# Narrow expert blocks that split half of each unsplit weight piece, a first weight piece taken by k tile, and a gather moved between two half turns

**Profile.** One profiled execution on the slowest core, in us unless ns is written; L12 is line 12 of the kernel. 1 busy time (PEld: TensorE's weight loads), 2 busy tenths in 40 slices (PEclk: granted clock), 3 DMA queues, 4 the chain that ended last, 5 costly groups with the idle time before them and its releaser, 6 DMA issues.

```text
span 1332.6 us, 17566 instructions
## 1 busy us (share of the span) xinstructions
PE 1292.8 (97%) x6490; PEld 1037.4 (78%) x6494; DVE 1065.3 (80%) x943; ACT 852.1 (64%) x748; POOL 6.7 (1%) x43
## 2 busy tenths in 40 slices
PE   6999999999999999999999999999999999999996
PEld 5989999987877887667888766788876678887664
DVE  5777555577749997889988788899879899887886
ACT  5355444453447766778767677776767787676774
POOL 0001000000000000000000000000000000000000
PEclk9999999999989999999999999999999999999999
DMA  9657555563079998999999899999989999998991
GB/s 328 219 165 243 186 184 187 187 204 126 1 262 393 387 357 314 395 394 393 394 393 388 321 394 395 392 394 393 370 318 394 396 391 394 393 387 314 393 392 52
DMA packets 194222, 419.18 MB, mean 315 GB/s; under 512 B 8544, under 2 KB 40800, under 8 KB 194144
## 3 DMA queue, kind: packets, MB, share of 16 engines
q1 hardware_dynamic: 193136, 415.83, 85.1%
q10 hardware_dynamic: 1008, 2.24, 0.5%
HBM read 416.99 MB, written 1.05 MB: 314 GB/s over the span
## 4 chain that ended last, share of the span: by engine, by line
PE 92%; DVE 5%; issue 1%; ACT 1%; DMA 0%; DVEq 0%; ACTq 0%
PE bank L1405 56%; PE bank L1753 20%; PE bank L1770 6%; DVE low L1041 2%; PE bank L1826 2%; PE bank L1784 1%; PE bank L1745 1%; PE bank L1450 1%; PE bank L1622 1%; PE bank L1832 1%; PE bank L1833 1%; PE bank L1729 1%; DVE low L842 1%; PE bank L1643 0%; PE bank L1414 0%
## 5 line engine op out<-in xcount | busy, mean ns | idle before, releaser
L1041 DVE TENSOR_TENSOR low<-ring,w_hi 128x2048 fp32r<-128x2048 f32 x312 | 702.1, 2286 | 75.8 <-ACT w_hi L646 74.9
L646 ACT CAST w_hi<-ring 128x2048 fp32r<-128x2048 f32 x312 | 586.6, 1910 | 109.3 <-PE bank L1405 95.1
L1405 PE MATMUL bank<-w_hi,gT_hi 128*128 128x512 f32 x448 | 179.2, 400 | 0.0
L1405 PE MATMUL bank<-low,gT_hi 128*128 128x512 f32 x448 | 176.6, 394 | 0.0
L1405 PE MATMUL bank<-w_hi,gT_lo 128*128 128x512 f32 x448 | 176.6, 394 | 0.0
L842 DVE TENSOR_TENSOR low<-ring,w_hi 128x2048 fp32r<-128x2048 f32 x56 | 127.0, 2286 | 18.8 <-ACT w_hi L553 18.6
L1753 PE MATMUL bank<-w_hi,gT_hi 128*128 128x512 f32 x352 | 140.9, 400 | 0.0
L1753 PE MATMUL bank<-low,gT_hi 128*128 128x512 f32 x352 | 138.7, 394 | 0.0
L1405 PE MATMUL bank<-xT_hi,w_hi 128*128 128x256 f32 x448 | 125.7, 281 | 0.0
L1405 PE MATMUL bank<-xT_hi,low 128*128 128x256 f32 x448 | 125.5, 280 | 0.0
L1405 PE MATMUL bank<-xT_lo,w_hi 128*128 128x256 f32 x448 | 125.4, 280 | 0.0
(11 more groups left out here) (269 smaller groups left out, 1753.1 us busy)
## 6 DMA issues: line engine op xcount, KB each, us to landing
ring<-in_od_exp_wg SPq DMA_DIRECT2D x112, 1024.0 KB, 9.7
ring<-in_od_exp_wu SPq DMA_DIRECT2D x112, 1024.0 KB, 10.9
ring<-in_od_exp_wd SPq DMA_DIRECT2D x112, 1024.0 KB, 10.7
ring<-in_ev_ffn_wg SPq DMA_DIRECT2D x11, 1024.0 KB, 5.3
ring<-in_ev_ffn_wu SPq DMA_DIRECT2D x11, 1024.0 KB, 5.2
ring<-in_ev_ffn_wd SPq DMA_DIRECT2D x11, 1024.0 KB, 4.9
ring<-in_ev_w_in SPq DMA_DIRECT2D x10, 1024.0 KB, 10.4
ring<-in_od_w_qkv SPq DMA_DIRECT2D x5, 1024.0 KB, 5.1
```

Of the source, the lines that this page charges most:

```text
L646: nc.scalar.copy(w_hi[:, (FRONT + i) % SPLITS, :], ring[q % RING][:]).then_inc(hi_ready, 1)
L1041: nc.vector.tensor_tensor(low[q % RING][:], ring[q % RING][:], w_hi[:, (FRONT + i) % SPLITS, :].bitcast(F32), ALU.subtract).then_inc(lo_re ...
L1405: ins = mm(dst, fixed, moving, start=start and i == 0, stop=stop and i == 2)
```

**Timings so far.**

| what | value |
|---|---|
| time, median of 3 runs | 1335.14 us (1333.31 to 1335.16) |
| the profiled execution, its own time | 1334.32 us |
| span of the profiled execution | 1332.6 us |
| mean granted TensorE clock | 0.993 |
| PE, DVE, ACT busy | 1292.8, 1065.3, 852.1 us (97%, 80%, 64%) |
| share of PE in the chain that ended last | 92% |
| low part of an expert piece, DVE, 128x2048 | 2286 ns, 312 times |
| cast of an expert piece, ACT, 128x2048 | 1910 ns, 312 times |
| bytes in flight during the experts | 390 to 397 GB/s where the queue is full, 285 to 313 GB/s in four stretches of 25 us at a wide block's end |
| `gT_whole` cast, start of the first and of the last narrow block | 518.2 and 1213.8 us |
| DVE's waits in 510 to 630 us, the first narrow block | 7.7 us for the fold products, 7.1 us for casts |

**Task.**

```python
h = h + conv_gmlp_mixer(rms_norm(h, ev_norm1_g), ev_w_in, ...)    # w_in 1024 x 2560
h = h + swiglu(rms_norm(h, ev_norm2_g), wg, wu, wd)               # 1024 x 2816
h = h + swa_sink_attention(rms_norm(h, od_norm1_g), positions, ...)
h = h + moe_swiglu(rms_norm(h, od_norm2_g), router_w, wg, wu, wd) # 8 experts, 1024 x 3584
return rms_norm(h, final_norm_g)
# one expert, on the rows of the tokens routed to it
y = (silu(xb @ wg[e]) * (xb @ wu[e])) @ wd[e]
```

**Modification.** Three parts. First, the pieces in `WHOLE` are now cast and subtracted for their first two k tiles (1024 of 2048 columns) and multiplied like split pieces there; only k tiles 2 and 3 are multiplied raw. Each of the 42 pieces of a narrow block so takes a slot of `w_hi`. Second, at the end of a narrow block the third early low part of the next block comes after the low part of the last hidden tile. Third, at the two ends of the front: V0 comes in four loads, each cast, subtracted and multiplied by itself, with the norm of tile 1 put between them; and the gather of tile 0 comes before the last turn and routing product, with the experts' counts in a bank and a group of products of their own, after the ranks.

```diff
-SPLIT_AT = {False: tuple(range(EP)), True: tuple(q for q in range(EP) if q not in WHOLE)}
-
-assert len(SPLIT_AT[True]) % SPLITS == 0 and max(WHOLE) < EP - SPLITS
+SPLIT_KT = 2
+
+
+def split_columns(narrow, q):
+
+    return SPLIT_KT * N if narrow and q in WHOLE else PIECE
...
+                for k in range(4):
+                    sp.dma_start(v_part(ring_a[V0], k), rows(ev_w_in[0], k, 1, 3 * CONV + GM, GM)).then_inc(
+                        landed_v[k] if k < 3 else landed[V0], 16)
+                continue
...
+        def v_hi(k):
+
+            act.wait_ge(landed_v[k] if k < 3 else landed[V0], 16)
+            nc.scalar.copy(hi(V0, 4)[:, k:k + 1, :], v_part(ring_a[V0], k)).then_inc(v_hi_ready if k < 3 else hi_ready, 1)
+
         norm_square(0)
-        turned_hi(0, 0, NORM_BANKS)
-        split_hi(V0)
+        for k in range(2):
+            v_hi(k)
+        turned_hi(0, 0, NORM_BANKS, (0,))
+        for k in range(2, 4):
+            v_hi(k)
+        at[0] = V0 + 1
         norm_square(1)
+        turned_hi(0, 0, NORM_BANKS, (1,))
         split_hi(V0 + 1)
...
         def expert_hi(b, q, narrow=False):
-            i = SPLIT_AT[narrow].index(q)
-            before = SPLIT_AT[narrow][i - SPLITS] if i >= SPLITS else i - SPLITS
+            c = slice(0, split_columns(narrow, q))
             act.wait_ge(landed[q % RING], land_count(b, q))
-            act.wait_ge(piece_used, count(b, EP, FRONT + before + 1))
-            nc.scalar.copy(w_hi[:, (FRONT + i) % SPLITS, :], ring[q % RING][:]).then_inc(hi_ready, 1)
+            act.wait_ge(piece_used, count(b, EP, FRONT + q - SPLITS + 1))
+            nc.scalar.copy(w_hi[:, (FRONT + q) % SPLITS, c], ring[q % RING][:, c]).then_inc(hi_ready, 1)
 
         def expert_his(b, q0, q1, narrow=False):
-            for q in SPLIT_AT[narrow]:
-                if q0 <= q < q1:
-                    expert_hi(b, q, narrow)
+            for q in range(q0, q1):
+                expert_hi(b, q, narrow)
...
+        def v_lo(k):
+
+            if k < 3:
+                dve.wait_ge(v_hi_ready, k + 1)
+            else:
+                dve.wait_ge(hi_ready, V0 + 1)
+            nc.vector.tensor_tensor(v_part(low_a[V0], k), v_part(ring_a[V0], k), hi(V0, 4)[:, k:k + 1, :].bitcast(F32),
+                                    ALU.subtract).then_inc(v_lo_ready if k < 3 else lo_ready, 1)
+
         norm_scale(0)
-        turned_lo(0, 0, NORM_BANKS)
-        split_lo(V0)
+        v_lo(0)
+        turned_lo(0, 0, NORM_BANKS, (0,))
+        for k in range(1, 4):
+            v_lo(k)
+        at[0] = V0 + 1
         norm_scale(1)
+        turned_lo(0, 0, NORM_BANKS, (1,))
+        turned_lo(0, 1, NORM_BANKS, (0,))
         split_lo(V0 + 1)
-        turned_lo(0, 1, NORM_BANKS)
+        turned_lo(0, 1, NORM_BANKS, (1,))
         split_lo(U0)
...
-            i = SPLIT_AT[narrow].index(q)
-            dve.wait_ge(hi_ready, split_count(b, narrow, i + 1))
-            nc.vector.tensor_tensor(low[q % RING][:], ring[q % RING][:],
-                                    w_hi[:, (FRONT + i) % SPLITS, :].bitcast(F32), ALU.subtract).then_inc(lo_ready, 1)
+            c = slice(0, split_columns(narrow, q))
+            dve.wait_ge(hi_ready, split_count(b, q + 1))
+            nc.vector.tensor_tensor(low[q % RING][:, c], ring[q % RING][:, c],
+                                    w_hi[:, (FRONT + q) % SPLITS, c].bitcast(F32), ALU.subtract).then_inc(lo_ready, 1)
...
+        dve.wait_ge(counted, 1)
+        then(nc.vector.tensor_copy(count_e[:], bank[5][:, NE:2 * NE]))
         expert_los((None, 0, 0), 3, 4)
...
+            early = EARLY - 1 if narrow else EARLY
             if follows is not None:
-                expert_los(later(b), 0, EARLY, follows == "narrow")
+                expert_los(later(b), 0, early, follows == "narrow")
             hidden_lo(b, EU - 1, narrow)
             if follows is not None:
+                expert_los(later(b), early, EARLY, follows == "narrow")
                 gathered_lo(later(b), follows == "narrow")
                 expert_los(later(b), EARLY, AHEAD, follows == "narrow")
...
-        pe.wait_ge(xT_lo_ready, 2)
-        for i in range(2):
-            tokens_product(V0 + i, 4 * i, 4, N, (6, 7), tiles=(0,))
-            if i == 0:
-                norm_turn(0, 1)
+        pe.wait_ge(xT_lo_ready, 1)
+        for k in range(4):
+            if k < 3:
+                pe.wait_ge(v_lo_ready, k + 1)
+            else:
+                pe.wait_ge(lo_ready, V0 + 1)
+            mm3(bank[6][:], True, (hi(V0, 4)[:, k, :], lo(V0, 4)[:, k, :]), (xT_hi[:, k, 0:P], xT_lo[:, k, 0:P]), k == 0, False)
+        norm_turn(0, 1)
+        pe.wait_ge(xT_lo_ready, 3)
+        tokens_product(V0, 0, 4, N, (6, 7), tiles=(1,))
+        tokens_product(V0 + 1, 4, 4, N, (6, 7), tiles=(0,))
         pe.wait_ge(xT_lo_ready, 4)
-        for i in range(2):
-            tokens_product(V0 + i, 4 * i, 4, N, (6, 7), tiles=(1,))
+        tokens_product(V0 + 1, 4, 4, N, (6, 7), tiles=(1,))
         pe.wait_ge(pool_spw, 1)
...
+        def gather_tile(a):
+
+            pe.wait_ge(xs_ready, a + 1)
+            pe.wait_ge(pick_ready, a + 1)
+            for k in range(KT):
+                ins = mm(bank[2 + k // 4][:, P * (k % 4):P * (k % 4) + P], xn[:, a, P * k:P * k + P], pick[:, a, :],
+                         start=a == 0 and k % 4 == 0, stop=a == TT - 1 and k % 4 == 3, skip_group_check=True)
+                if a == TT - 1 and k % 4 == 3:
+                    ins.then_inc(gathered, 1)
...
         route(1, 0)
+        gather_tile(0)
         turn_tokens(1, 1)
         route(1, 1)
 
-        def gather_tile(a):
-
-            pe.wait_ge(xs_ready, a + 1)
-            pe.wait_ge(pick_ready, a + 1)
-            for k in range(KT):
-                ins = mm(bank[2 + k // 4][:, P * (k % 4):P * (k % 4) + P], xn[:, a, P * k:P * k + P], pick[:, a, :],
-                         start=a == 0 and k % 4 == 0, stop=a == TT - 1 and k % 4 == 3, skip_group_check=True)
-                if a == TT - 1 and k % 4 == 3:
-                    ins.then_inc(gathered, 1)
-
-        gather_tile(0)
         pe.wait_ge(sel_ready, TT)
-        mm(r[:, 0:NE], tri[:], sel[:, 1, :], start=False, stop=True)
-        mm(r[:, NE:2 * NE], ones[:], sel[:, 0, :], start=True, stop=False)
-        mm(r[:, NE:2 * NE], ones[:], sel[:, 1, :], start=False, stop=True).then_inc(rank_done, 1)
+        mm(r[:, 0:NE], tri[:], sel[:, 1, :], start=False, stop=True).then_inc(rank_done, 1)
+        for a in range(TT):
+            ins = mm(bank[5][:, NE:2 * NE], ones[:], sel[:, a, :], start=a == 0, stop=a == TT - 1)
+        ins.then_inc(counted, 1)
...
-            whole = narrow and q in WHOLE
-            if whole:
-                pe.wait_ge(landed[q % RING], land_count(b, q))
-                if q == WHOLE[0]:
-                    pe.wait_ge(gT_whole_ready, count(narrow_place(b), 2, 2))
-            else:
-                at = SPLIT_AT[narrow].index(q)
-                pe.wait_ge(lo_ready, split_count(b, narrow, at + 1))
+            split_kt = split_columns(narrow, q) // N
+            pe.wait_ge(lo_ready, split_count(b, q + 1))
+            if narrow and q == WHOLE[0]:
+                pe.wait_ge(gT_whole_ready, count(narrow_place(b), 2, 2))
             for kk in range(4):
                 k = k0 + kk
-                if whole:
+                if kk >= split_kt:
                     raw = ring[q % RING][:].rearrange("p (k n) -> p k n", k=4)
                     ins = mm(dst[0:HALF, :], gT_whole[:, k, :], raw[:, kk, :], start=False, stop=True,
                              skip_group_check=True)
                     continue
-                w = (hi_of(at, 4)[:, kk, :], lo(FRONT + q, 4)[:, kk, :])
+                w = (hi_of(q, 4)[:, kk, :], lo(FRONT + q, 4)[:, kk, :])
                 if narrow:
-                    end = k == KT - 1 or q + 1 in WHOLE and kk == 3
+                    end = k == KT - 1 or kk == split_kt - 1 < 3
                     ins = both_halves(dst[:], w, gT_hi[:, k, :], k == 0, end)
                 else:
                     ins = mm3(dst[:], True, w, (gT_hi[:, k, :], gT_lo[:, k, :]), k == 0, k == KT - 1)
```

More of the change, by code:

```diff
@@ L281, in build @@
     landed = [sem(f"landed{s}") for s in range(RING)]
+    landed_v = [sem(f"landed_v{k}") for k in range(3)]
+    v_hi_ready, v_lo_ready = sem("v_hi_ready"), sem("v_lo_ready")
     hi_ready, lo_ready, piece_used = sem("hi_ready"), sem("lo_ready"), sem("piece_used")
@@ L310, in build @@
     xTr_ready, sel_ready, rank_done, routed = sem("xTr_ready"), sem("sel_ready"), sem("rank_done"), sem("routed")
+    counted = sem("counted")
     rstd_ready, xs_ready, rank0_done = sem("rstd_ready"), sem("xs_ready"), sem("rank0_done")
@@ L355, in front_source, with v_part @@
         return rows(od_w_o[0], 2 * (p - WO0), 2, 0, D), 2
+    def v_part(piece, k):
+        return piece[:].rearrange("p (k n) -> p k n", k=4)[:, k:k + 1, :]
     def hi(p, nk):
@@ L383, in count, with split_count @@
```

(39 more changed lines are left out.)

**Predicted.** TensorE, 97% busy, was taken to bound the experts. The terms 15 + 6 + 2.5 + 1 = 24.5 us, rounded down to 23 for waits that reappear, gave 1312 us, range 1304 to 1322.

**Effect.** Faster: a run takes 1.7% less time than it did.

The changed kernel takes 1311.72 us (median of 4 runs, 1310.23 to 1312.74) against 1334.59 us for the kernel before (1333.31 to 1335.16), 22.9 us less; the ratio is 0.9829, with a 95% interval of 0.9812 to 0.9846. The profiled execution took 1310.23 us, the fastest of the four; its span is 1308.5 us (1332.6 before), the mean granted clock 0.995.

What follows compares the result with a forecast made beforehand.

Steps and rivals of the forecast that it cites:

- waits that would reappear: Whole kernel: the terms' sum of 24.5 us was rounded down to 23 us for waits expected to reappear.
- The split: Six pieces of four narrow blocks: half of each at the split price saves 20.6 us; 13 to 18 counted, best guess 15.
- VectorE as a second limit: Narrow blocks' six-piece units: VectorE's work rises to some 13.7 us, TensorE's falls to 13.1, so both end close together.
- The ends of the narrow blocks: Three narrow-block ends: one fewer early low part ahead of the last hidden one frees 2.0 us each, 6 us.
- The start: Kernel's start: by k tile the first product starts some 4 us sooner; tile 1's norm and second piece leave 2.5 us.
- The gather: Before the experts: moving tile 0's 3.4 us gather, ahead of tile 1's ranks, into a 1.7 us idle gives 1 us.
- Loads allow it: Block pairs: 88 MB take 223 us at 395 GB/s, against 231.8 us between narrow blocks before and about 226 after.
- The rival: Narrow blocks: VectorE's waits are latency, so 24 half low parts add 27.4 us against 9.5 gained: 1353 us; slower 0.04.

**Why the forecast came out, and which of its terms did not.**

The forecast was 1312 us, the time is 1311.7 us. That they lie so close is luck: of its four terms the largest was 4.2 us too high and the second 2.9 us too low, and 1.5 us had been taken off the sum for waits that would reappear, without a row behind it.

**The main cause.** The kernel is 22.9 us faster, and two parts of the change make nearly all of it: with the split of the six pieces taken back the kernel took 1322.5 us, 10.8 us more, and with the third early low part put back it took 1320.6 us, 8.9 us more. With the gather put back it took 1.9 us more, with the start of before 2.1 us more. The four add up to 23.7 us. Each of these differences carries some 3 us of uncertainty, so the last two rest on the traces: the experts begin 3.1 us later without the gather's move, and 2.5 us later without the new start.

**The split was counted at 15 us and is worth 10.8 us: this term failed, in its size and in its reason.** The prices of the products were right: a k tile of 512 columns costs TensorE 0.23 us for each split product and 0.90 us raw, and the distance from one turn of the hidden tile to the next fell by 0.8 us in every unit of the first narrow block (14.40, 14.49, 14.41, 14.62 and 14.01 us before, 13.58, 13.71, 13.63, 13.84 and 13.24 us after). A piece saves 0.8 us and not 0.86 us, over 24 pieces some 19 us. The Trainium skill's page "FP8 and Floating Point Precision" (TensorE Precision Notes) says that true float32 takes four passes through the array. The trace agrees, with 0.90 us against 0.23 us, 3.8 times. The forecast then cut its 20.6 us down to 15 us, on the ground that in a unit of six pieces VectorE's 13.7 us and TensorE's 13.1 us would end close together, VectorE as the longer one. The 13.1 us was wrong for most units: it came from the one unit (14.0 us long) in which TensorE has neither a scatter nor the turning of the pick matrix, and which is 13.24 us after the change; in the others TensorE has 13.6 to 13.8 us of work of its own. And VectorE doesn't hold the units back: with its half low parts cut to 64 columns they stayed at 13.63 and 13.84 us. What was lost lies elsewhere. 3.7 us went at the ends of the four narrow blocks, where TensorE now waits for VectorE (1.37 us in the first block; with the low parts cut this wait is gone, and the kernel took 4.3 us less). Some 2.7 us went behind the loop's return: there the first turn comes 25.7 and 25.6 us after the gather, against 22.5 us in a narrow block without a return, 3.1 us later; with the pieces unsplit it came 25.0 against 23.3 us after it, 1.8 us later. These two losses leave some 12.5 us, near the 12.0 us between the spans of the two traces; the medians give 10.8 us. The loss behind the return is the least certain part, as one trace of each kernel shows it, and with only the gather put back, which leaves these blocks as they are, the first turns came another 0.7 and 1.3 us later.

**VectorE as a second limit was right, one step further on.** At two k tiles TensorE's 13.6 to 13.8 us and VectorE's 13.67 us, from one e_a to the next, are all but equal, and VectorE is busy for 25.00 of 25 us. Its timeline after the change:

```profile
552.15 0.68 DVE L1355 TENSOR_TENSOR e_a<-e_a,bank 128x512 f32<-128x512 f32 x1
...
553.35 7.83 DVE L1074 TENSOR_TENSOR low<-ring,w_hi 128x1024 fp32r<-128x1024 f32 x4
...
565.83 0.68 DVE L1355 TENSOR_TENSOR e_a<-e_a,bank 128x512 f32<-128x512 f32 x1
```

With three k tiles split the later units were 14.0 to 14.5 us, and the kernel took 1325.3 us, 13.6 us more. The forecast's 13.7 us for VectorE was right for the units with a scatter, but it doesn't follow from the figures given for it: 14.0 us less 0.86 us of wait plus 1.14 us is 14.3 us. The unit that these were read from is 13.93 us after the change. The 1.14 us for a half low part was right as what it adds to the chain: three whole ones and a half one take 7.83 us, where three whole ones took 6.69 us. Taken alone, the instruction lasts 1.22 us. By the Trainium skill's page "VectorE: DVE Perf Modes" (The TRN2 errata — SBUF-src ops pay a fixed extra latency per instruction) a float32 `tensor_tensor` takes (N + 151) / 0.96 ns, measured there at 512 and 2048 columns. The trace agrees at 1024 columns too, with 1.22 us against 1224 ns by the formula.

**The ends of the narrow blocks were counted at 6 us and are worth 8.9 us: undersized.** At the end of a narrow block TensorE waited 2.01 us for the low part of the last hidden tile, which stood behind three early low parts. That wait is gone from each of three ends, as forecast. What the forecast left out is what a wait drags behind it. With the old order back in place the granted clock fell to 0.50 for 3.4 us after one of the three waits, and TensorE did 8 products in 3 us instead of 14; the wide blocks were 2.2, 3.8 and 2.2 us longer, 8.2 us in all. The two narrow blocks behind a loop's return were 2.0 us longer together, which isn't shown to be the order's: with only the gather put back they were 1.9 us longer as well. The kernel before shows the same after one of its three waits, where the granted clock falls at 855 us and the wide distance is 128.4 us instead of 126.9 us.

**The start was counted at 2.5 us and is worth 2.1 us by the medians:** right within the uncertainty. With the first weight piece loaded, cast and subtracted as a whole again the experts begin 2.5 us later, and the ratios give 4.3 us. The first product starts at 10.71 instead of 15.17 us, but the spatial weights' turn, behind the whole first product group, at 26.5 instead of 29.2 us. Of the 1.8 us between these, 1.3 us go behind the turn of tile 1's norm, where TensorE waits 0.96 us for tile 1's low part, so tile 1 takes back most of the rest, as forecast.

**The gather was counted at 1 us and is worth 1.9 us:** small and undersized. The forecast took 3.4 us for the gather in either place and let 1.7 us of it hide in an idle. The 3.4 us were read off a row in which the granted clock was 0.50; next to the attention's products the same 16 products take 2.03 us and fit the idle. So the experts start 3.1 us sooner than with the gather put back. But the first wide block is then 1.3 us longer, with two waits of TensorE of 0.5 and 0.6 us, where the trace with the gather put back has one of 0.2 us. That the move brings these waits is not shown: the kernel before, with the gather in its late place, has them too (0.3 and 0.6 us), and its first wide block is 118.9 us long.

**Loads allow it: right, and barely.** From gather to gather a pair of blocks takes 225.6, 228.2 and 228.1 us against the 223 us that 88 MB need at 395 GB/s, and ScalarE waits for a load in the experts three times, 1.8 us in all, which before it did not. These are the two rows of these waits in the trace after (for what, total us, times, longest):

```profile
ACT w_hi L665 <- DMA ring<-in_od_exp_wd: 1.0, 2, 0.6
...
ACT w_hi L665 <- DMA ring<-in_od_exp_wu: 0.8, 1, 0.8
```

**The rival.** Slower, at 1353 us, would have needed every half low part to lengthen its unit. It did not happen, since VectorE had idle time for two k tiles (0.86 and 1.49 us of wait for the fold in two units that the trace of before shows). With three k tiles split the later units do lengthen, to 14.0 to 14.5 us.

**Open.** The wait at the loop's return is in the changed kernel and in all six variants, and not in the kernel before. TensorE waits there up to 2.3 us with no releaser in the trace, or up to 2.7 us for ScalarE's fold. ScalarE waits 3.0 to 4.5 us before a cast, at nine of the 14 returns with no releaser, at the others put down to TensorE. In the changed kernel it costs 3.1 us at each of two returns, so 6.2 us of what the change could have given. Neither the split, nor the order at the ends, nor the gather, nor the start brings it alone, as each was taken back by itself. It isn't a late load: at the same place in the changed kernel the pieces whose casts waited had landed 19.8 and 20.9 us before. The DMA records show what goes with it. These are their rows of the kind "instruction" between 700 and 800 us, a stretch that holds the first return, in the kernel before and then in the changed kernel (packets, MB, share of the time of 16 engines):

```profile
q8 instruction: 6, 0.10, 0.4%
```

```profile
q8 instruction: 5, 0.08, 0.3%
q14 instruction: 4, 0.03, 0.1%
```

The kernel before has no packet on queue 14 there, and the changed kernel and each of the six variants have four; around the second return (930 to 1030 us) it is the same. So the wait goes with four instruction packets at each return that the kernel before doesn't have; by their name they load program code. That they cause it is not shown, and where the loop's instructions lie in memory was not tried.

**What to carry to other kernels.**

When one engine's work is moved to another, add up both engines' work in the same unit of the loop, one with all its side work, before deciding which of them will bind; here both came out near 13.7 us, and of the three sizes that were timed (no k tile, two, three) two was the best, with 13.6 us lost at three. Take away a wait of the matmul engine even if it is short, since it can drag a stretch at half clock behind it (1.6 us here, behind one wait in three). When code is added to a loop, look at its return in the new trace. Read the granted clock of a row before using its duration as a price.

**What the runs showed of the hardware.**

- A wait of TensorE of 2.01 us was followed in some cases by 3.4 us at a granted clock of 0.50 (1.2 GHz) and in others by none: after one of three such waits in the kernel before, and after one of three with the old order put back. Such a stretch cost 1.6 us. The Trainium skill's page "TensorE: Matmul & The Clock Gate" (What's actually happening) says that activity releases the throttle and that the clock goes by how busy the engine has been recently. The traces agree as far as idle comes ahead of each fall, at the front with products of 8 columns between.
- The routing products and the waits around them left the gathers behind them at the half level: 3.76 us for 16 float32 products of 128 columns, against 2.03 us at the full level.
- VectorE ran for 75 us without a gap (25.00 of 25 us, three times in a row), so a chain of its instructions leaves no idle time that the profile shows. Three whole low parts in such a chain take 6.69 us, 2.2 us each, though the instruction alone lasts 2.29 us.
- At the return of a loop TensorE waited up to 2.7 us and ScalarE up to 4.5 us in seven kernels out of eight, mostly with nothing that released them. Four instruction packets of queue 14 fell into the 100 us around each return in these seven, and none in the eighth, which has no such wait.
